# Merging the first two blocks of a fused decoder step: rows loaded ahead of the conditioning weights, rows split by pairs of conditioning steps, six products grown tile by tile

## The chip, the core and the metric

The kernel runs on one core of a Trainium2 chip. The metric is the device time of one execution in microseconds (us). The median of three runs of the kernel before is 2386.09 us (2381.39 to 2388.67). The core has a matrix engine (TensorE, PE in the rows; its weight loads are PEld), a vector engine (DVE), a scalar engine (ACT), GpSimd (POOL) and a queue engine (SP) that here only issues transfers. Each engine works through its own list of instructions in order and waits on counters (semaphores) that the others raise.

## What is computed

One inference step of a two-layer decoder, for a prompt of 1024 rows and 32 sample rows (8 sequences of 4), all 1024 wide, in float32. Only the beginning of layer 0 is touched by the change:

```python
mod = silu(c) @ w_mod[0] + b_mod[0]              # c: 9 conditioning vectors (1 prompt, 8 sample)
sh1, sc1, g1, sh2, sc2, g2 = split(mod, 6)       # six vectors of 1024 for each c
h = x * rsqrt(mean(x * x) + 1e-6) * norm_mix_g   # over the 1024 columns of a row
h = h * (1 + sc1) + sh1
proj = h @ w_in                                   # queries, keys, values, indexer
```

Behind it stand the sparse attention, the output product, a squared-ReLU MLP, and the second layer with a pooling mixer and another MLP.

## The kernel before

**Layout.** The activations live transposed in SBUF: x is [128, 8, 1056], the 1024 columns of the model as 8 column tiles (index k) of 128 partitions, the 1056 rows (1024 prompt, 32 sample) along the free axis. Products take float32 accuracy from three products of rounded halves: a row tile is split in an upper half `hhi` and a rest `hlo`, a weight tile in `whi` and `wlo`, and `products` issues, for every k, whi×hhi, whi×hlo and wlo×hhi, each of 128x352 (a third of the rows, index c). A "unit" is one weight tile of 8x128x128: `load_unit` brings it into `wraw`, `split_unit_hi` rounds it on ACT (`whi`), `split_unit_lo` subtracts on POOL (`wlo`). There are two slots, for even and odd units.

**First block (L801 to L936).** SP issues the constants, the conditioning vectors, and then row tiles (`xrow`, 512 KB each, four buffers) and steps of `w_mod` (`mraw`, 1 MB each, four buffers) in turn. For each of nine row tiles PE transposes it (L859), ACT copies it to x (L889) and squares it (L895), and POOL adds the squares in three instructions (L904 to L906). The conditioning vector for layer 0 is made in steps of 256 columns: a product of the step's weights with silu(c) (`mod_product`, L440), a copy of the resulting rows by DVE (L927), a transposing product (`mod_turns`, L447) and the addition of the bias (`mod_bias`, L454). Eight steps give the shift (steps 0 to 3, column tiles 0 to 7 of sh1) and the scale (steps 4 to 7); `finish_mod` (L463) then folds the gains in. PE ends the block with the mean squares of the rows (`norm_tensor`, L617).

**Second block (L938 to L1095).** A barrier of all engines parts the blocks. ACT issues a spill of x to memory (L986, L987), then takes the square root (L624); DVE makes diagonal matrices of the roots (L641); PE spreads them over all partitions in PSUM (`norm_spread`, L650). Then `split_rows_vector` and `split_rows_scalar` make the halves of the rows in 24 pieces, for c in 0..2 and k in 0..7: DVE scales (L695), ACT shifts and rounds (L703), DVE subtracts (L724). The six products `FIRST` (units 0 and 1, the values; three thirds of the rows each) run behind them, each over all eight k before the next begins, PE waiting for the pieces by `norm_rows`. A product that is complete raises `down_ready`. Units 2 to 8 follow, three products each, with twelve further conditioning steps between them (`MOD_AFTER`). ACT's upper half of unit 2 waits for `down_ready` 5, since product 5 of the six, (0, 2), is the last that reads slot 0.

From there PE runs one product behind the other to the end of the block.

Of the kernel before, what the change touches and what calls it, by code (L numbers as in the profile page):

```python
# [14 lines left out]
D = 1024  # L15
SEQ = 1024
NB = 8
# [126 lines left out]
def hybrid_step(nc, x_prompt, x_sample, cache_k, cache_v, cache_kidx, state_pool, page_table, c_prompt, c_sample,  # L144
# [3 lines left out]
    with ctx:  # L148
# [51 lines left out]
        mraw = put("mraw", [P, 4, KT8, 256])  # L200
        xrow = put("xrow", [P, 4, D])
# [6 lines left out]
        mrow = put("mrow", [P, 2, 256])  # L208
        assert mrow.manual_sbuf_range[1] <= s1
# [57 lines left out]
        assert mrow_q.manual_sbuf_range[1] <= n1  # L267
# [62 lines left out]
        xrow_in = [sem(f"xrow_in{i}") for i in range(4)]  # L330
        mraw_in = [sem(f"mraw_in{i}") for i in range(4)]
# [22 lines left out]
        mraw1_in = [sem(f"mraw1_in{i}") for i in range(8)]  # L354
# [56 lines left out]
        MOD_LIST = ([(0, m) for m in range(M_FIRST)] + [(1, m) for m in range(MOD_STEPS)]  # L411
# [13 lines left out]
        MOD_SLOT = ([n % 3 for n in range(M_PROJ)] + [3 + n % 2 for n in range(M_INDEX)]  # L425
                    + [5 + n % 3 for n in range(M_SELECT + M_REST)])

        def load_mod1(sp, n):

            load_mod_step(sp, M_FIRST + n, MOD_HOME[MOD_SLOT[n]][:, :, :], mraw1_in[MOD_SLOT[n]])  # L430

        def mod1_landed(pe, n):
            pe.wait_ge(mraw1_in[MOD_SLOT[n]], 16 * MOD_SLOT[:n + 1].count(MOD_SLOT[n]))
            return MOD_HOME[MOD_SLOT[n]]
# [67 lines left out]
        def norm_rows(pe, sn):  # L502
            def ready(c, k):
# [5 lines left out]
                if c == 2 and k == 0:  # L509
                    pe.wait_ge(hs_done, sn + 1)  # L510
# [47 lines left out]
        T_BASE = (0, 25, 50)  # L558
        H_BASE = (0, 25, 42)
        L_BASE = (0, 24, 40)  # L560
# [239 lines left out]
        NH = M_FIRST  # L800
        with nc.Block() as block:  # L801
            @block.sync
            def _(sp):
# [4 lines left out]
                def load_mod(n):  # L808
                    if n >= 4:
                        sp.wait_ge(mod_mm, n - 3)  # L810
                    load_mod_step(sp, n, mraw[:, n % 4], mraw_in[n % 4])

                def load_x(i):
                    if i >= 4:
                        sp.wait_ge(xt_ready, i - 3)
                    src = x_prompt[0, i * P:(i + 1) * P, :] if i < TILES else x_sample.rearrange("b t d -> (b t) d")
                    sp.dma_start(xrow[0:src.shape[0], i % 4, :], src).then_inc(xrow_in[i % 4], 16)
# [3 lines left out]
                for n in range(2):  # L821
                    load_mod(n)
# [6 lines left out]
                for i in range(2, 4):  # L829
                    load_x(i)  # L830
                    load_mod(i)
                for i in range(4, TILES + 1):
                    load_x(i)
                    if i < NH:
                        load_mod(i)
                for u in range(2):
                    load_unit(sp, u, raw8(u % 2), dsa_w_in[0, :, u_in_cols(u)].rearrange(
                        "(k p) c -> p k c", p=P), first=True)

            @block.tensor  # L840
            def _(pe):
                pe.wait_ge(cst_in, 16)
                pe.wait_ge(crow_in, 32)
                for k in range(KT8):
                    ins = pe.transpose(bank(6)[:, 9 * k:9 * k + 9], crow[0:9, k * P:(k + 1) * P], ident_of(9))
                ins.then_inc(crow_t, 1)
                pe.wait_ge(vrow_in, 80)
                pe.transpose(bank(7)[:, 0:48], vrow[0:48, 0, :], ident_of(48)).then_inc(gains_t, 1)
                pe.transpose(bank(7)[:, 128:224], vrow[0:96, 1, :], ident_of(96)).then_inc(gains_t, 1)
                pe.wait_ge(csil_done, 1)  # L850
                pe.wait_ge(gains_done, 2)

                def tile_of_x(i):
                    pe.wait_ge(xrow_in[i % 4], 16 * (i // 4 + 1))
# [1662 lines left out]
```

## Time and profile before

| what | us |
|---|---|
| median of 3 runs | 2386.09 |
| lowest, highest | 2381.39, 2388.67 |
| the profiled execution: its own time | 2383.11 |
| its span | 2381.4 |
| PE busy | 2237.2 (94%) |
| DVE, ACT, POOL busy | 1011.1, 777.1, 633.9 |
| granted TensorE clock, mean of the span | 0.972 of full |
| moved by DMA | 170.31 MB, mean 72 GB/s |

PE is busy for 94% of the span. Over the 40 slices of the page its busy tenths are 5, 9, 9, 8, 8, 9, 9, 5 in the first eight and mostly 9 behind them; DMA's tenths are 8, 4, 5, 4, 4, 6, 4, 4 in the first eight. The granted clock (PEclk) has two levels in these rows, 1.00 (2.4 GHz) and 0.50 (1.2 GHz); a mean in between says that a stretch holds both. A row of the views gives a line of the kernel, an engine, an operation and its tiles, and in brackets how long the engine stood idle before it and what ended that.

### The profile page before, as it was taken

The numbers are of one execution on the slowest core, as the hardware profiler recorded it, in microseconds if no ns is written. First come the engines' busy times: TensorE is split into PE (matmuls) and PEld (weight loads), VectorE is DVE, ScalarE is ACT, GpSimd is POOL, SyncE is SP. The second block draws the span as 40 slices with busy tenths as digits, with TensorE's granted clock in tenths as the row PEclk, the third lists the DMA queues.
The fourth block names the chain that finished last, engine by engine and source line by source line (L and its number), as shares of the span: only waits on it lengthen the run. The fifth ranks groups of instructions, "written<-read, shape, count | busy, mean of one in ns | idle before, by whom it ended". The sixth has DMA issues, their size and how long they took to land. (4 is left out here: it accounts for less than half of the span.)

```text
span 2381.4 us, 37312 instructions
## 1 busy us (share of the span) xinstructions
PE 2237.2 (94%) x13854; PEld 2058.8 (86%) x13854; DVE 1011.1 (42%) x2500; ACT 777.1 (33%) x1410; POOL 633.9 (27%) x387
## 2 busy tenths in 40 slices
PE   5998899589989999999999999889999999999997
PEld 4885488345578999999999999878999999999996
DVE  2425788776435433233233233456332332332335
ACT  4204577655534312212212212444112122122123
POOL 4110111257736222222222222441222222222223
PEclk8998999789999999999999999999999999999999
DMA  8454464400033111111111112101111111111111
GB/s 307 133 169 139 143 212 145 141 19 1 1 126 88 45 54 45 44 44 45 52 44 44 44 45 73 35 13 35 52 45 44 44 49 48 44 44 44 49 39 73
DMA packets 208671, 170.31 MB, mean 72 GB/s; under 512 B 14478, under 2 KB 202110, under 8 KB 208566
## 3 DMA queue, kind: packets, MB, share of 16 engines
q1 hardware_dynamic: 201917, 154.64, 20.9%
q10 hardware_dynamic: 4160, 8.65, 1.0%
q0 software_dynamic: 2496, 5.77, 0.9%
q8 instruction: 56, 0.92, 0.2%
q14 instruction: 42, 0.34, 0.0%
HBM read 155.85 MB, written 11.64 MB: 70 GB/s over the span
## 5 line engine op out<-in xcount | busy, mean ns | idle before, releaser
L523 PE MATMUL pair<-hhi,whi 128*128 128x352 f32 x2184 | 717.1, 328 | 33.3 <-DVE hlo L724 8.8
L524 PE MATMUL pair<-hlo,whi 128*128 128x352 f32 x2184 | 705.6, 323 | 0.0
L525 PE MATMUL pair<-hhi,wlo 128*128 128x352 f32 x2184 | 705.4, 323 | 0.0
L2137 POOL TENSOR_TENSOR wlo<-wraw,whi 128x1024 fp32r<-128x1024 f32 x127 | 304.6, 2399 | 1145.9 <-ACT whi L2087 1144.7
L523 PE MATMUL pair<-hidh,whi 128*128 128x352 f32 x1536 | 495.9, 323 | 0.0
L524 PE MATMUL pair<-hidl,whi 128*128 128x352 f32 x1536 | 493.1, 321 | 0.0
L525 PE MATMUL pair<-hidh,wlo 128*128 128x352 f32 x1536 | 492.6, 321 | 0.0
L535 DVE SCALAR_TENSOR_TENSOR x<-pair,mod,x 128x352 f32<-128x352 f32 (+1 forms) x432 | 247.3, 572 | 515.5 <-PE pair L525 514.5
L523 PEld LDWEIGHTS pair<-hhi,whi 128*128 128x128 f32 x2184 | 413.1, 189 | 44.4 <-issue 24.1
L524 PEld LDWEIGHTS pair<-hlo,whi 128*128 128x128 f32 x2184 | 414.1, 190 | 0.4
L525 PEld LDWEIGHTS pair<-hhi,wlo 128*128 128x128 f32 x2184 | 412.6, 189 | 0.5
L2087 ACT ACTIVATE whi<-wraw 128x1024 fp32r<-128x1024 f32 x126 | 132.6, 1053 | 609.6 <-PE pair L525 609.6
L2189 DVE TENSOR_TENSOR squ<-relu 128x352 f32<-128x352 f32 x192 | 101.5, 529 | 496.7 <-ACT relu L2095 496.6
L524 PEld LDWEIGHTS pair<-hidl,whi 128*128 128x128 f32 x1536 | 288.9, 188 | 0.0
L523 PEld LDWEIGHTS pair<-hidh,whi 128*128 128x128 f32 x1536 | 288.7, 188 | 0.0
L525 PEld LDWEIGHTS pair<-hidh,wlo 128*128 128x128 f32 x1536 | 288.1, 188 | 0.0
L2095 ACT ACTIVATE relu<-pair 128x352 f32<-128x352 f32 x192 | 89.0, 464 | 472.0 <-PE pair L525 472.0
L493 POOL TENSOR_TENSOR wlo<-wraw,whi 128x1024 fp32r<-128x1024 f32 x36 | 88.9, 2472 | 280.6 <-ACT whi L489 280.6
L1875 POOL TENSOR_SCALAR ss<-ss,small 128x128 f32<-128x128 f32 (+7 forms) x64 | 118.4, 1853 | 82.3 <-DVE small L1882 81.8
L2193 DVE TENSOR_TENSOR hidl<-squ,hidh 128x352 fp32r<-128x352 f32 x192 | 100.8, 525 | 21.1 <-DVE squ L2189 1.9
L2097 ACT ACTIVATE hidh<-relu 128x352 fp32r<-128x352 f32 x192 | 95.8, 499 | 6.1
L1451 ACT ACTIVATE junk_a<-score,cand 128x1024 f32<-128x1024 f32 (+2 forms) x93 | 83.9, 902 | 42.5 <-DVE cand L1532 30.7
(276 smaller groups left out, 1968.6 us busy)
## 6 DMA issues: line engine op xcount, KB each, us to landing
wraw<-in_w_up_dram SPq DMA_DIRECT2D x64, 512.0 KB, 3.9
wraw<-in_w_down_dram SPq DMA_DIRECT2D x64, 512.0 KB, 3.4
mraw_i<-in_w_mod_dram SPq DMA_DIRECT2D x20, 1024.0 KB, 7.1
mraw_q<-in_w_mod_dram SPq DMA_DIRECT2D x12, 1024.0 KB, 5.1
mraw<-in_w_mod_dram SPq DMA_DIRECT2D x8, 1024.0 KB, 9.1
wraw<-in_dsa_w_in_dram SPq DMA_DIRECT2D x16, 512.0 KB, 6.0
mraw_w<-in_w_mod_dram SPq DMA_DIRECT2D x8, 1024.0 KB, 5.2
wraw<-in_dsa_w_o_dram SPq DMA_DIRECT2D x16, 512.0 KB, 4.0
```

The source lines that it names most:

```text
L493: pool.tensor_tensor(wlo[:, slot, :], wraw[:, slot, :], whi[:, slot, :], ALU.subtract).then_inc(lo_ready, 1)
L523: pe.matmul(out, a, hi[:, kr, r], start=(n == 0), stop=False)
L524: pe.matmul(out, a, lo[:, kr, r], start=False, stop=False)
L525: last = pe.matmul(out, b, hi[:, kr, r], start=False, stop=(n == len(ks) - 1))
L535: ins = dve.scalar_tensor_tensor(out=xs, in0=ps[:, 0:n], scalar=mod[:, layer, gate + d, 0:1], in1=xs, op0=ALU.mult, op1=ALU.add)
L1875: pool.tensor_scalar(ss[:, n % SR, 0:L], ss[:, n % SR, 0:L], small[:, 12 + n % SR:13 + n % SR], None, ALU.mult).then_inc(prob_done, 1)
L2087: act.activation(whi[:, slot(k), :], wraw[:, slot(k), :], ACT.Copy).then_inc(hi_ready, 1)
L2095: act.activation(relu[:, p % 3, :], up_bank(f, c, first)[:, 0:CW], ACT.Relu).then_inc(up_empty, 1)
L2097: act.activation(hidh[:, f, c * CW:(c + 1) * CW], relu[:, p % 3, :], ACT.Square).then_inc(square_done, 1)
L2137: pool.tensor_tensor(wlo[:, slot(k), :], wraw[:, slot(k), :], whi[:, slot(k), :], ALU.subtract).then_inc(lo_ready, 1)
L2189: dve.tensor_tensor(squ[:, p % 3, :], relu[:, p % 3, :], relu[:, p % 3, :], ALU.mult).then_inc(hid_square, 1)
L2193: dve.tensor_tensor(hidl[:, f, c * CW:(c + 1) * CW], squ[:, p % 3, :], hidh[:, f, c * CW:(c + 1) * CW], ALU.subtract).then_inc(hid_ready, 1)
```

## The change

The first two blocks become one, and five things move.

1. SP issues all nine row tiles ahead of the first conditioning step; `xrow` has six buffers. The conditioning steps of layer 0 use the three buffers `mraw_q`, so step n waits for product n−3. The order of steps (`MOD_LIST`) becomes scale, shift, scale, shift: steps 2i and 2i+1 complete column tiles 2i and 2i+1, "pair" i.
2. The roots are copied from PSUM to a tile `root0` in SBUF by ACT, for all rows.
3. The rows are split tile by tile (1024 rows in one instruction, through `tt2`): `pair_scaled`, `pair_upper`, `pair_lower`, and `pair_samples` for the 32 sample rows.
4. The six products grow side by side in six PSUM banks: `grow(k)` adds, for column tile k, the 18 matmuls of all six. PE does the steps of the next pair (`first_steps(i + 1)`) ahead of the growth of pair i.
5. The spill of x and the barrier: ACT issues the spill behind the last rows' upper halves, and the barrier between the blocks is gone.

The diff, cut to what matters here:

```diff
-        MOD_LIST = ([(0, m) for m in range(M_FIRST)] + [(1, m) for m in range(MOD_STEPS)]
+        MOD_LIST = ([(0, m) for i in range(M_FIRST // 2) for m in (M_FIRST // 2 + i, i)] + [(1, m) for m in range(MOD_STEPS)]
...
+        def pair_scaled(dve, k):
+            if k >= 2:
+                dve.wait_ge(lo_done, k - 1)
+            dve.scalar_tensor_tensor(out=tt2[:, k % 2, :], in0=x[:, k, 0:SEQ], scalar=mod[:, 0, 8 + k, 0:1],
+                                     in1=root0[:, 0:SEQ], op0=ALU.mult, op1=ALU.mult).then_inc(t_ready, 1)
...
@@ sync
+                for i in range(2, TILES + 1):
+                    load_x(i)
+                for n in range(3):
+                    load_mod1(sp, n - M_FIRST)
+                    if n == 1:
+                        for u in range(2):
+                            load_unit(...)
+                for n in range(3, M_FIRST):
+                    sp.wait_ge(mod_mm, n - 2)
+                    load_mod1(sp, n - M_FIRST)
@@ tensor
+                def first_steps(i):
+                    for n in (2 * i, 2 * i + 1):
+                        weights = mod1_landed(pe, n - M_FIRST)
...
+                        mod_product(pe, bank(M_BANK[n % 2]), weights)
+                    for n in (2 * i, 2 * i + 1):
+                        pe.wait_ge(mod_row, n + 1)
+                        mod_turns(pe, bank(M_BANK[n % 2])[:, 256:512], mrow_q[:, n % 2, :])
+                def grow(k):
+                    pe.wait_ge(lo_done, k + 1)
+                    pe.wait_ge(hs0_done, k // 2 + 1)
+                    for u, c in FIRST:
...
+                        pe.matmul(out, wh, hhi[:, k, r], start=(k == 0), stop=False)
+                        pe.matmul(out, wh, hlo[:, k, r], start=False, stop=False)
+                        ins = pe.matmul(out, wl, hhi[:, k, r], start=False, stop=(k == KT8 - 1))
+                        if k == KT8 - 1:
+                            ins.then_inc(down_ready, 1)
...
+                first_steps(0)
...
+                norm_tensor(pe, 0)
...
                 norm_spread(pe, 0)
+                pe.wait_ge(root0_copied, 2)
                 pe.wait_ge(hi_ready, 2)
                 pe.wait_ge(lo_ready, 2)
-                for u, c in FIRST:
-                    products(...)
+                for i in range(PAIRS):
+                    if i + 1 < PAIRS:
+                        first_steps(i + 1)
+                    grow(2 * i)
+                    grow(2 * i + 1)
@@ scalar
-                act.dma_start(... x_out ...)
                 norm_root(act, 0)
+                act.activation(root0[:, 0:SEQ], wide(3), ACT.Copy).then_inc(root0_copied, 1)
+                act.activation(root0[:, SEQ:ROWS], bank(5)[:, 0:NS], ACT.Copy).then_inc(root0_copied, 1)
                 part(0)
                 part(1)
-                split_rows_scalar(act, 0, 0, 0)
+                for i in range(PAIRS):
+                    pair_upper(act, 2 * i)
+                    pair_upper(act, 2 * i + 1)
...
+                act.dma_start(... x_out ...)
                 part(2)
@@ vector
+                for i in range(PAIRS):
+                    k, more = 2 * i, i + 1 < PAIRS
+                    pair_scaled(dve, k)
+                    pair_scaled(dve, k + 1)
+                    pair_samples(dve, i)
+                    if more:
+                        take_row(k + 2)
+                    pair_lower(dve, k)
+                    if more:
+                        take_row(k + 3)
+                    pair_lower(dve, k + 1)
...
+                    if more:
+                        take_bias(k + 2)
+                        take_bias(k + 3)
+                        scales(i + 1)
```

How the instructions stand now. On ACT, around the norm, before (L624 is the root, L489 the upper halves of units 0 and 1, L703 the shifted rows):

```order
L986 DMA out_dram<-x 128x8x1024
L987 DMA out_dram<-x 1024x1x32
L624 ACT_TABLE_LOAD
L624 ACTIVATE ny<-nr 128x9 [waits nr_ready]
L489 ACTIVATE whi<-wraw 128x1024 [waits raw_in0]
L489 ACTIVATE whi<-wraw 128x1024 [waits raw_in1]
L703 ACTIVATE hhi<-tt,mod 128x352 [waits t_ready] x16
```

And on ACT in the changed kernel (L626 is the root, L1030 and L1031 the copies of the roots, L491 the upper halves, L820 the shifted rows):

```order
L626 ACT_TABLE_LOAD
L626 ACTIVATE ny<-nr 128x9 [waits nr_ready]
L1030 ACTIVATE root_123<-pair 128x1024 [waits root_mm]
L1031 ACTIVATE root_123<-pair 128x32
L491 ACTIVATE whi<-wraw 128x1024 [waits raw_in0]
L491 ACTIVATE whi<-wraw 128x1024 [waits raw_in1]
L820 ACTIVATE hhi<-tt_103,mod 128x1024 [waits t_ready] x2
```

The spill left its place ahead of the root, and the copies of the roots, which wait for the whole spread, came between the root and the upper halves of units 0 and 1.

On DVE in the changed kernel, the work of one pair that has a pair behind it (L810 scaled, L828 samples, L1083 the rows of a conditioning step, L815 lower, L1116 samples' lower, L456 bias):

```order
L810 SCALAR_TENSOR_TENSOR tt_103<-x,mod,root_123 128x1024 [waits lo_done,vchain]
L810 SCALAR_TENSOR_TENSOR tt_103<-x,mod,root_123 128x1024 [waits lo_done]
L828 TENSOR_TENSOR ts<-ts,mod 128x64
L828 TENSOR_TENSOR ts<-ts,mod 128x64 [waits vchain]
L1083 COPY mrow_q<-pair 128x256 [waits mod_t,mod_mm]
L815 SCALAR_TENSOR_TENSOR hlo<-tt_103,mod,hhi 128x1024 [waits hh_ready]
L1083 COPY mrow_q<-pair 128x256 [waits mod_t,mod_mm]
L815 SCALAR_TENSOR_TENSOR hlo<-tt_103,mod,hhi 128x1024 [waits hh_ready]
L1116 TENSOR_TENSOR hlo<-ts,hhi 128x2x32 [waits hh_ready]
L456 TENSOR_TENSOR mod<-pair,bmod 128x18 [waits mod_t] x2
L1091 SCALAR_TENSOR_TENSOR mod<-mod,gains 128x18 [waits mod_done]
```

Before, DVE's work for a piece of the rows was two instructions with no conditioning between them:

```order
L695 SCALAR_TENSOR_TENSOR tt<-x,mod,pair 128x352 [waits root_mm,lo_done]
L724 SCALAR_TENSOR_TENSOR hlo<-tt,mod,hhi 128x352 [waits hh_ready]
L695 SCALAR_TENSOR_TENSOR tt<-x,mod,pair 128x352 [waits root_mm,lo_done]
L724 SCALAR_TENSOR_TENSOR hlo<-tt,mod,hhi 128x352 [waits hh_ready]
L695 SCALAR_TENSOR_TENSOR tt<-x,mod,pair 128x352 [waits root_mm,lo_done]
```

The copy of a step's rows now stands between the scaled and the lower rows of the pair before it.

On PE in the changed kernel, from the spread (L652) to the first growth (L442 is the product of a step, L449 its turn, L927 to L929 the growth):

```order
L652 MATMUL pair<-diag,cst 128x128 x7
L652 MATMUL pair<-diag,cst 128x32
L442 MATMUL pair<-mraw_q_121,csil 32x256 [waits mraw1_in2,lo_ready,mod_done,hi_ready,root0_copied]
L442 MATMUL pair<-mraw_q_121,csil 32x256 x7
L442 MATMUL pair<-mraw_q_119,csil 32x256 [waits mod_done,mraw1_in0]
L442 MATMUL pair<-mraw_q_119,csil 32x256 x7
L449 MATMUL pair<-cst,mrow_q 128x9 [waits mod_row]
L449 MATMUL pair<-cst,mrow_q 128x9
L449 MATMUL pair<-cst,mrow_q 128x9 [waits mod_row]
L449 MATMUL pair<-cst,mrow_q 128x9
L927 MATMUL pair<-hhi,whi 128x352 [waits hs0_done,lo_done]
L928 MATMUL pair<-hlo,whi 128x352
```

Before, the first product stood directly behind the spread:

```order
L650 MATMUL pair<-diag,cst 128x128 [waits diag_ready]
L650 MATMUL pair<-diag,cst 128x128 x7
L650 MATMUL pair<-diag,cst 128x32
L523 MATMUL pair<-hhi,whi 128x352 [waits lo_done,lo_ready,hi_ready]
L524 MATMUL pair<-hlo,whi 128x352
```

Two products and two turns of the conditioning came between the spread and the first growth, and the wait for both halves of units 0 and 1 stands on the first of them.

## Rows read from the trace of the kernel before

**Rows 1.** Windows: start:end, length, engines busy (instructions), granted clock, DMA share, GB/s.
```profile
0.00:42.00 42.00, 25.03 (x242) 17.44 (x242) 6.31 (x21) 18.61 (x20) 19.66 (x28) 1.00 0.98 342
42.00:57.80 15.80, 8.24 (x39) 7.98 (x38) 5.83 (x13) 5.31 (x8) 6.53 (x5) 0.50 0.54 203
```

**Rows 2.** The tile xrow, issue to landing.
```profile
DMA to landing us min/median/max: 4.7/5.8/11.2
```

**Rows 3.** Timeline, row tiles: start, duration, engine, line, operation, [idle before].
```profile
2.04 0.83 SPq L817 DMA_DIRECT2D xrow<-in_x_prompt_dram  x2
...
15.48 1.94 PE L859 MATMUL pair<-cst,xrow 128*128 128x128 f32 x8 [0.51 <-issue]
...
19.65 1.27 POOL L904 TENSOR_TENSOR sqx<-sqx 128x512 f32<-128x512 f32 x1 [19.06 <-ACT sqx L895]
...
31.15 1.28 POOL L904 TENSOR_TENSOR sqx<-sqx 128x512 f32<-128x512 f32 x1
...
33.73 1.27 POOL L904 TENSOR_TENSOR sqx<-sqx 128x512 f32<-128x512 f32 x1
...
42.43 0.45 POOL L904 TENSOR_TENSOR sqx<-sqx 128x128 f32<-128x128 f32 x1 [0.45 <-ACT sqx L895]
...
43.75 3.97 PE L617 MATMUL pair<-cst,acc 128*128 128x1 f32 x18 [1.54 <-POOL acc L906]
```

**Rows 4.** Timeline, the norm here and at the second layer's first norm.
```profile
48.04 0.17 DVE L632 TENSOR_SCALAR nv<-pair 128x9 f32<-128x9 f32 x1 [5.07 <-PEq L801]
...
49.23 1.28 ACT L624 ACT_TABLE_LOAD   x1 [6.87 <-issue]
...
52.79 4.05 PE L650 MATMUL pair<-diag,cst 128*128 128x128 f32 x18 [5.07 <-DVE diag L641]
...
1519.16 0.17 DVE L632 TENSOR_SCALAR nv<-pair 128x9 f32<-128x9 f32 x1 [3.02 <-PEq L2036]
...
1521.87 4.05 PE L650 MATMUL pair<-diag,cst 128*128 128x128 f32 x18 [3.04 <-DVE diag L641]
1525.96 1.02 ACT L2254 ACTIVATE root_sb<-pair 128x1024 f32<-128x1024 f32 x1 [6.14 <-PE pair L650]
```

**Rows 5.** Timeline, the first block's norm to the first products: POOL, DVE, PE.
```profile
51.38 1.36 DVE L641 TENSOR_TENSOR diag<-cst,nz 128x1152 f32<-128x1152 f32 x1
...
51.75 5.51 POOL L493 TENSOR_TENSOR wlo<-wraw,whi 128x1024 fp32r<-128x1024 f32 x2 [8.14 <-ACT whi L489]
...
56.38 1.26 DVE L724 SCALAR_TENSOR_TENSOR hlo<-tt,mod,hhi 128x352 fp32r<-128x352 f32 x1
...
57.79 0.63 PE L523 MATMUL pair<-hhi,whi 128*128 128x352 f32 x1 [0.96 <-DVE hlo L724]
...
58.06 0.57 DVE L724 SCALAR_TENSOR_TENSOR hlo<-tt,mod,hhi 128x352 fp32r<-128x352 f32 x1
```

**Rows 6.** DVE by line and shape: busy us, mean ns of one, idle before.
```profile
L2392 DVE SCALAR_TENSOR_TENSOR tt<-x,mod,root_sb 128x1024 f32<-128x1024 f32 x8 | 10.1, 1279 | 5.2 <-ACT root_sb L2254 5.2
L1079 DVE COPY mrow_q<-pair 128x256 f32<-128x256 f32 x12 | 5.1, 424 | 5.1 <-PE pair L440 5.1
```

**Rows 7.** Timeline, the product of one conditioning step.
```profile
23.61 1.07 PE L440 MATMUL pair<-mraw,csil 128*32 128x256 f32 x16
```

**Rows 8.** Windows of PE: start:end, length, busy (instructions), clock, DMA share, GB/s.
```profile
72.20:74.40 2.20, 0.00 (x0) 1.00 0.00 0
76.00:79.00 3.00, 3.00 (x12) 0.50 0.00 0
82.00:88.00 6.00, 6.00 (x39) 1.00 0.00 1
```

**Rows 9.** Timeline, from the fifth of the six products to unit 2.
```profile
85.35 0.52 DVE L1059 COPY vt<-pair 128x352 f32<-128x352 f32 x1 [1.75 <-PE pair L525]
...
86.89 2.40 POOL L493 TENSOR_TENSOR wlo<-wraw,whi 128x1024 fp32r<-128x1024 f32 x1 [29.63 <-ACT whi L489]
...
89.39 0.40 PE L523 MATMUL pair<-hhi,whi 128*128 128x352 f32 x1 [0.26 <-issue]
```

More of the change, by code:

```diff
@@ L353, in hybrid_step @@
         q_moved = [sem(f"q_moved{i}") for i in range(2)]
-        mraw1_in = [sem(f"mraw1_in{i}") for i in range(8)]
+        mraw1_in = [sem(f"mraw1_in{i}") for i in range(3)]
         x_out, x_in, kts1_done = sem("x_out"), sem("x_in"), sem("kts1_done")
@@ L937, in hybrid_step @@
-        MOD_AFTER = {8 + n * 3 // 2: n for n in range(M_PROJ)}
-        with nc.Block() as block:
-            @block.sync
-            def _(sp):
-                for n in range(2):
-                    load_mod1(sp, n)
+                for n in range(3):
+                    load_mod1(sp, n - M_FIRST)
+                    if n == 1:
+                        for u in range(2):
+                            load_unit(sp, u, raw8(u % 2), dsa_w_in[0, :, u_in_cols(u)].rearrange(
+                                "(k p) c -> p k c", p=P), first=True)
@@ new lines, in _ @@
+            @block.gpsimd
+            def _(pool):
+                for i in range(TILES + 1):
+                    n = P if i < TILES else NS
+                    pool.wait_ge(sqx_ready, i + 1)
+                    s = sqx[:, i % 2, :, 0:n]
+                    chain(pool, pool.tensor_tensor(s[:, 0:4, :], s[:, 0:4, :], s[:, 4:8, :], ALU.add), "p", pchain)
+                    chain(pool, pool.tensor_tensor(s[:, 0:2, :], s[:, 0:2, :], s[:, 2:4, :], ALU.add), "p", pchain)
+                    pool.tensor_tensor(acc_rows[:, i * P:i * P + n], s[:, 0, :], s[:, 1, :],
+                                       ALU.add).then_inc(acc_done, 1)
+                for u in range(U_Q):
+                    split_unit_lo(pool, u, u % 2)
@@ new lines, in take_bias, with scales @@
+                def take_bias(n):
+                    mod_bias(dve, n, bank(M_BANK[n % 2])[:, 256:512])
+                def scales(i):
+                    dve.wait_ge(mod_done, 2 * i + 2)
+                    a = mod[:, 0, 8 + 2 * i:10 + 2 * i, :]
+                    chain(dve, dve.scalar_tensor_tensor(out=a, in0=a, scalar=1.0, in1=gains[:, 2 * i:2 * i + 2]
+                                                        .unsqueeze(2).to_broadcast([P, 2, 9]),
+                                                        op0=ALU.add, op1=ALU.mult), "v", vchain)
@@ new lines, in _ @@
+                for n in range(2):
+                    take_row(n)
+                for n in range(2):
+                    take_bias(n)
+                scales(0)
+                norm_diagonals(dve, 0)
+                dve.wait_ge(root0_copied, 2)
+                chain(dve, dve.tensor_tensor(ts[:], x[:, :, SEQ:ROWS], root0[:, SEQ:ROWS].unsqueeze(1)
+                                             .to_broadcast([P, KT8, NS]), ALU.mult), "v", vchain)
+                for i in range(PAIRS):
[9 more added lines that the diff above has]
+                    pair_lower(dve, k + 1)
+                    dve.wait_ge(hh_ready, 3 * i + 3)
+                    dve.tensor_tensor(hlo[:, k:k + 2, SEQ:ROWS], ts[:, k:k + 2], hhi[:, k:k + 2, SEQ:ROWS],
+                                      ALU.subtract).then_inc(hs0_done, 1)
+                    if more:
+                        take_bias(k + 2)
+                        take_bias(k + 3)
+                        scales(i + 1)
```

287 lines of the change are left out of this document (131 added, 156 removed).

## The prediction

> **What bounds the kernel now.** I read the windows first, then the timeline of each engine. The windows show three stages ahead of unit 2. Up to 42 us the transfer engines are full: DMA share 0.98 at 342 GB/s, PE busy 25 of 42 us [rows 1]. Then comes the norm, a chain through all engines with PE at the lower clock, 0.50 [rows 1], to the first product at 57.79 [rows 5]. Then the six products, up to unit 2 at 89.39 [rows 9]. Behind it PE's busy tenths on the page are 8 and 9 to the end of the block, and nothing of the code there changes in order or in size. So the change is worth what it moves the start of unit 2, and I look for that one time.
>
> **How the durations are used.** They come from the profiled execution: span 2381.4 us, own time 2383.1, which is 3.0 below the median of the three runs, 2386.1. I sum against 2383.1 and add 3.0 at the end. One measurement of this kernel tells about 0.3%, 7.2 us, from no change.
>
> **1. Rows in first.** The first row tile is issued at 2.04 [rows 3]; the shortest landing is 4.7 us [rows 2], so it is there at 6.75. Before, PE began it at 15.48, because it waited for the gains and biases, and POOL's first addition started 4.17 us later, at 19.65 [rows 3]. With the same 4.17 us POOL now starts at 10.9. POOL then sets the pace: its additions for a tile begin 33.73 − 31.15 = 2.58 us apart [rows 3], more than PE's 1.94 (even at that slower size) or ACT's two instructions. Eight tiles end at 10.9 + 20.6 = 31.5; the sample tile takes 43.75 − 42.43 = 1.32 to the mean squares [rows 3]. They start at 32.85 instead of 43.75: 10.9 us gained. The tiles themselves are 4.7 MB, at 342 GB/s 14 us, so the transfers keep up. The first pair's two steps of 1 MB are there by about 23 and are worked off while POOL still adds: free.
>
> **2. Norm.** From the start of L617 to the start of the spread it took 52.79 − 43.75 = 9.04 us. Two things go. ACT's table load stood behind the issues of the spill, at 49.23; now it has no wait and ACT is idle ahead of it. At the second layer, where nothing stands before the root, L632 to L650 took 1521.87 − 1519.16 = 2.71 us against 52.79 − 48.04 = 4.75 here [rows 4]: 2.0 gained. The barrier stood between 47.72 (L617's end) and 48.04; about 0.2 of that goes. So the spread runs from 32.85 + 6.8 = 39.65 to 43.7, with its 4.05 us [rows 4].
>
> **3. Root copy and lower halves: where the gain is spent.** Before, DVE began to scale from PSUM while the spread was still running. Now ACT's copy of 1.02 us waits for the whole spread [rows 4], and a second, small one follows (0.2, by the smallest ACT instructions): roots in SBUF at 44.95. Worse, the upper halves of units 0 and 1 stand behind these copies on ACT, about 1.0 each (the size of the root copy), and POOL's lower halves behind them, and PE takes nothing further until both lower halves are there. Before, those were made during the spread and ended at 51.75 + 5.51 = 57.26, just ahead of the first product [rows 5].
>
> POOL and DVE also meet. The row at 56.38 shows a subtraction of 1.26 us beside POOL's lower half, which ended at 57.26; the same instruction took 0.57 at 58.06 [rows 5]. Of the two lower halves, which together took 5.51 where one alone takes 2.40 [rows 5, 9], the first began while DVE's L641 ran to 51.38 + 1.36 = 52.74. So each waits for the other to end. Scaling from `root0` has all its tensors in SBUF, where before it read the roots in PSUM. Played through: DVE multiplies the samples (0.4) and scales tile 0 (about 1.2) to 46.65; POOL, asking since 46.0, works to 48.9; DVE scales tile 1 to 50.0; POOL ends the second lower half at 52.25. PE starts the products of steps 2 and 3 at 52.3. Without the meeting it would be 50.3, so this is 1.9 us, bounded by 0 and by one whole instruction of POOL, 2.4.
>
> The Trainium skill states the same in "SBUF — State Buffer", section "SBUF: two separate sides": the port pair that DVE and GpSimd share is an exclusive lock, also for a DVE operation with two SBUF inputs, and the loser blocks for the whole instruction. By that rule the sum is the one given here, without it 1.9 us less; the rows of this trace agree with the rule.
>
> **4. The first growth.** PE has stood idle since 43.7; in this trace the level was 0.50 through the norm [rows 1], and a step's product takes 1.07 us at full clock [rows 7]; at the lower one up to twice that, and by the matmuls of part 5 1.8 times. I take 1.94. Product of step 2 ends at 54.25, of step 3 at 56.15. DVE: copy of row 2 (0.42 [rows 6]) to 54.75, lower of tile 0 (1.2: L2392 has the shape, 1.28 with 0.08 overlapped [rows 6]) to 55.95, copy of row 3 to 56.6, lower of tile 1 to 57.85, samples 0.25. Growth, which waits for the samples' part of the pair, starts at 58.2. Before, the first product began at 57.79. **The 12.9 us of parts 1 and 2 are gone, with 0.4 lost.**
>
> **5. The growth.** Each pair is 36 matmuls. Less two that straddle an edge, 37 in 6 us at full clock and 10 in 3 at 0.50 [rows 8] make 0.16 and 0.30 us each, so 5.8 us a pair at full clock. The first pair meets the slower level for part of it: 0.9 more, 6.7 (between 5.8 and 10.8). Between the growths of pairs 0 and 1, and 1 and 2, DVE and PE wait for each other in turn: the product of the next step can only run when PE has done the growth, DVE's copy of its rows waits for it, the two lowers stand behind that copy, and the growth waits for them. Product 1.07, copy 0.42, lower 1.2, copy 0.42, lower 1.2, samples 0.2, six hand-overs of some 0.05: 4.75 us, twice. The last pair has no steps behind it, and DVE's 6.2 us for it lie beside the growth of pair 2 (5.8): 0.5. End: 58.2 + 6.7 + 4.75 + 5.8 + 4.75 + 5.8 + 0.5 + 5.8 = 92.3. Before it was 89.39 − 0.26 = 89.13 [rows 9], with the same 144 matmuls.
>
> **6. Unit 2.** Before, product 5 of the six was complete 3.9 us ahead of product 6, and in that time ACT and POOL made unit 2: 85.35 to 89.39, 4.04 us, hidden but for 0.26 [rows 9]. Grown side by side, product 5 ends only 3 matmuls, 0.48 us, before product 6. So 4.04 − 0.48 = 3.6 us are open, and unit 2 starts at 95.9. Behind an idle stretch of 2.2 us the clock stood at 0.50 for at least 3 us [rows 8]: 10 matmuls or a few more at 0.14 extra, 1.5 us. I add that once, behind the 3.6: 97.4 in effect. The spill of x (4.2 MB) now begins at about 86 and lies beside units 2 and 3, whose weights were loaded earlier: nothing.
>
> **Sum.** 97.4 − 89.4 = 8.0 us slower: 2383.1 + 8.0 = 2391.1, and 2394 against the median.
>
> **Rivals.**
> *Not slower: the clock stays up and covers it.* PE now works on row tiles from 7 us. If the level is 1.00 in the norm, PE's parts of it take as little as half: L617 2.0 less, the spread 2.0, the two step products 1.8; the first growth loses its 0.9, and the stall ahead of unit 2 does not cost 1.5. Together 8.2: unit 2 starts where it did, 2386. With half of them the sum is +4, 2390, within 0.3%. It decides from 1 us of these on. For it: the mean level was 1.00 up to 42 us. Against it: the whole norm was at 0.50 [rows 1], and row tiles paced by POOL leave PE idle for 0.6 us or more of every 2.58. Chance 0.31.
>
> *Slower by more: the clock falls in each gap.* Two falls of 1.5 make +11, 2397; at 0.50 through all four pairs it is 36 × 0.14 = 5.0 more for the last three and 4.1 for the first, +27, 2413. Against it: in the gaps PE has some 3 of 4.75 us of work. Chance 0.18 for +11 or more. The Trainium skill, "TensorE: Matmul & The Clock Gate", section "HAM oscillation — how this bites in real kernels", describes a loop that stands idle between its bursts and starts each of them at the lower clock. By it the time would be that of this rival; the level behind the idle 2.2 us [rows 8] agrees with it.
>
> *A shorter way to the roots.* If POOL's pace does not bind and the mean squares start at 29, 4 us come off: 2390. Against it: POOL's additions stood end to end at 2.58 us. Chance 0.04, a time within 0.3%.
>
> *Faster: no gaps.* If the next pair's products ran ahead of the growth, the two gaps, 9.5 us, would be back, and with a clock that stays up the kernel would be 1.5 + 8.2 faster, 2376. The order of PE's list excludes the first. Chance 0.04.
>
> **How the numbers follow.** Forecast (+7.2 to +11) 0.43, more 0.18: slower by over 0.3% 0.61. Within 0.3% 0.31 + 0.04 = 0.35. Faster 0.04. The range holds 8 in 10: from 2386 (the clock rival whole) to 2402 (two falls, and a first pair that is slow throughout); the forecast's own is 2391 to 2398.
>
> **What would show it.** Right: L617 (now L619) starts at about 33; the first growth at about 58, behind two products of steps of 1.9 us; two gaps between growths of 4 to 5 us, each ended by DVE's lower; PE idle for about 3.5 us ahead of unit 2, released by POOL; one lower half on POOL longer than 3 us. Wrong: a first growth before 54, gaps under 3 us, or no idle time before unit 2; and a start of unit 2 at or before 89 in the changed trace would refute the whole.

## The result, and the profile after

| | median us | range | runs |
|---|---|---|---|
| before | 2386.22 | 2381.39 to 2389.52 | 14 |
| after | 2394.35 | 2389.11 to 2396.83 | 14 |

The ratio is 1.0035, with a 95% interval of 1.0026 to 1.0043: 8.1 us slower. The profiled execution of the changed kernel took 2392.03 us, its span is 2390.4, its mean granted clock 0.967 (before 0.972).

First the windows of the changed kernel (start:end, length, busy time of PE, PEld, DVE, ACT and POOL, granted clock, DMA share, GB/s), against [rows 1]:

```profile
0.00:33.80 33.80, 18.25 (x122) 14.26 (x123) 3.06 (x11) 19.35 (x21) 20.51 (x31) 0.81 0.95 322
33.80:59.00 25.20, 13.47 (x77) 11.24 (x77) 13.32 (x18) 5.69 (x8) 6.26 (x2) 0.57 0.14 46
```

The mean squares start 9.9 us earlier, but the chain from them to the first growth is now 25.2 us long instead of 14.0. The timeline shows what fills it (start, duration, engine, line, operation, [idle before]); it answers to [rows 3 to 5]:

```profile
7.75 4.24 PE L904 MATMUL pair<-cst,xrow 128*128 128x128 f32 x24 [2.02 <-DMA xrow<-in_x_prompt_dram]
...
11.95 1.27 POOL L1057 TENSOR_TENSOR sqx<-sqx 128x512 f32<-128x512 f32 x1 [11.36 <-ACT sqx L1009]
...
33.82 3.97 PE L619 MATMUL pair<-cst,acc 128*128 128x1 f32 x18 [2.92 <-POOL acc L1059]
...
40.71 4.02 PE L652 MATMUL pair<-diag,cst 128*128 128x128 f32 x18 [2.92 <-DVE diag L643]
44.77 1.02 ACT L1030 ACTIVATE root<-pair 128x1024 f32<-128x1024 f32 x1 [6.21 <-PE pair L652]
...
45.77 2.00 ACT L491 ACTIVATE whi<-wraw 128x1024 fp32r<-128x1024 f32 x2
...
46.38 4.58 DVE L810 SCALAR_TENSOR_TENSOR tt<-x,mod,root 128x1024 f32<-128x1024 f32 x2
46.90 6.26 POOL L495 TENSOR_TENSOR wlo<-wraw,whi 128x1024 fp32r<-128x1024 f32 x2 [13.23 <-ACT whi L491]
47.70 1.15 ACT L820 ACTIVATE hhi<-tt,mod 128x1024 fp32r<-128x1024 f32 x1
50.88 2.63 DVE L828 TENSOR_TENSOR ts<-ts,mod 128x64 f32<-128x64 f32 x2
50.99 1.15 ACT L820 ACTIVATE hhi<-tt,mod 128x1024 fp32r<-128x1024 f32 x1 [2.14 <-DVE tt L810]
```

The lower halves on POOL end at 53.16. PE waits for them, then for two conditioning products, before it may grow anything:

```profile
53.37 3.64 PE L442 MATMUL pair<-mraw_q,csil 128*32 128x256 f32 x32 [8.64 <-issue]
56.94 1.88 PE L449 MATMUL pair<-cst,mrow_q 128*128 128x9 f32 x8
58.97 0.63 PE L927 MATMUL pair<-hhi,whi 128*128 128x352 f32 x1
...
66.19 1.93 PE L442 MATMUL pair<-mraw_q,csil 128*32 128x256 f32 x32
...
69.34 0.61 PE L449 MATMUL pair<-cst,mrow_q 128*128 128x9 f32 x4 [0.67 <-DVE mrow_q L1083]
70.76 0.40 PE L927 MATMUL pair<-hhi,whi 128*128 128x352 f32 x1 [0.81 <-DVE hlo L1116]
...
78.23 1.93 PE L442 MATMUL pair<-mraw_q,csil 128*32 128x256 f32 x32
...
82.80 0.63 PE L927 MATMUL pair<-hhi,whi 128*128 128x352 f32 x1 [0.81 <-DVE hlo L1116]
...
99.07 0.40 PE L525 MATMUL pair<-hhi,whi 128*128 128x352 f32 x1 [3.20 <-issue]
...
112.26 1.07 PE L442 MATMUL pair<-mraw_q,csil 128*32 128x256 f32 x16
```

The two gaps (66.19 to 70.76, 78.23 to 82.80) and the 3.20 us ahead of unit 2 are there. The last row, the first conditioning product behind this stage, is the mark that I compare all kernels by. Before it stood at

```profile
101.15 1.07 PE L440 MATMUL pair<-mraw_q,csil 128*32 128x256 f32 x16
```

so the changed kernel is 11.1 us late there. Three windows of PE's clock show what the prediction's main case didn't hold:

```profile
72.00:75.00 3.00, 3.00 (x12) 3.00 (x11) 1.87 (x4) 2.44 (x3) 0.00 (x0) 0.51 1.15 351
...
82.00:86.00 4.00, 3.20 (x12) 3.23 (x13) 3.90 (x10) 1.56 (x2) 0.00 (x0) 0.57 0.47 164
...
100.00:102.00 2.00, 2.00 (x9) 2.00 (x8) 0.00 (x0) 0.00 (x0) 1.30 (x1) 0.50 0.91 202
```

The clock fell behind both gaps too, not only behind the stall. Of the 11.1 us, about 2 come back later: matching instructions of VectorE stand 12.1 us apart at 450 us of the kernel before, 9.7 at 490 and 9.4 at the end.

### The profile page after: what moved, and what is told of

The parts are those of the page before. It is cut to its first block and busy times, and to the rows that moved or that the text cites. A ratio compares the mean times of both kernels' runs of the same rounds, so it can differ in the third digit from the quotient of the medians.

```text
span 2390.4 us, 37247 instructions
## 1 busy us (share of the span) xinstructions
PE 2244.1 (94%) x13854; PEld 2066.1 (86%) x13854; DVE 1015.2 (42%) x2474; ACT 773.0 (32%) x1399; POOL 634.3 (27%) x387
## 5 line engine op out<-in xcount | busy, mean ns | idle before, releaser
L525 PE MATMUL pair<-hhi,whi 128*128 128x352 f32 (+1 forms) x2136 | 699.4, 327 | 31.7 <-issue 10.3
L526 PE MATMUL pair<-hlo,whi 128*128 128x352 f32 (+1 forms) x2136 | 689.3, 323 | 0.0
L527 PE MATMUL pair<-hhi,wlo 128*128 128x352 f32 (+1 forms) x2136 | 689.1, 323 | 0.0
L525 PEld LDWEIGHTS pair<-hhi,whi 128*128 128x128 f32 (+1 forms) x2136 | 403.2, 189 | 40.5 <-issue 26.0
L526 PEld LDWEIGHTS pair<-hlo,whi 128*128 128x128 f32 (+1 forms) x2136 | 404.1, 189 | 0.4
L527 PEld LDWEIGHTS pair<-hhi,wlo 128*128 128x128 f32 (+1 forms) x2136 | 403.0, 189 | 0.5
L2162 ACT ACTIVATE hidh<-relu 128x352 fp32r<-128x352 f32 x192 | 95.9, 499 | 6.1
```

The costliest lines, as they stand in the source:

```text
L525: pe.matmul(out, a, hi[:, kr, r], start=(n == 0), stop=False)
L526: pe.matmul(out, a, lo[:, kr, r], start=False, stop=False)
L527: last = pe.matmul(out, b, hi[:, kr, r], start=False, stop=(n == len(ks) - 1))
L2162: act.activation(hidh[:, f, c * CW:(c + 1) * CW], relu[:, p % 3, :], ACT.Square).then_inc(square_done, 1)
```

## The experiments

The ratios are to the kernel before on the same chip. The last column is the distance of the step's product, in the one profiled execution, from the 101.15 above; the mean squares alone start at 33.34 to 34.06 us in the profiles of the changed kernel and its variants, so 0.7 us of such a distance says nothing.

| kernel | ratio to before | 95% | median us | product at | against before |
|---|---|---|---|---|---|
| after | 1.0035 | 1.0026 to 1.0043 | 2394.35 | 112.26 | +11.1 |
| after, profiled again | one run | | 2400.78 | 109.25 | +8.1 |
| unit 0 first | 1.0019 | 1.0006 to 1.0033 | 2390.62 | 109.80 | +8.7 |
| lowers first | 1.0018 | 1.0008 to 1.0028 | 2389.35 | 103.95 | +2.8 |
| halves early | 1.0008 | 0.9996 to 1.0020 | 2387.19 | 103.34 | +2.2 |
| root from PSUM | 1.0022 | 1.0011 to 1.0034 | 2390.42 | 106.22 | +5.1 |
| before, stores late | 0.9986 | 0.9974 to 0.9998 | 2383.30 | 99.22 | −1.9 |
| three together | 0.9977 | 0.9965 to 0.9988 | 2382.28 | 96.56 | −4.6 |
| three, mixed order | 0.9968 | 0.9957 to 0.9979 | 2379.37 | 97.07 | −4.1 |

### Unit 0 first in the last pair

```diff
-                    grow(2 * i)
-                    grow(2 * i + 1)
+                    if i + 1 < PAIRS:
+                        grow(2 * i, GROWN)
+                        grow(2 * i + 1, GROWN)
+                    else:
+                        for u in range(2):
+                            for k in (2 * i, 2 * i + 1):
+                                grow(k, GROWN[3 * u:3 * u + 3])
...
-                                  (down_ready, 5 if u == 2 else 3 * (u - 1)) if u >= 2 else None)
+                                  (down_ready, 3 * (u - 1)) if u >= 2 else None)
```

`GROWN` is the six products with unit 0's three in front.

> Changed kernel, but for the last pair (tiles 6 and 7) the three products of unit 0 grow first and the three of unit 1 behind them, and the upper half of unit 2 waits for the third product instead of the fifth. Theory (the stall ahead of unit 2 is ACT and POOL making its halves, because product 5 ends 0.48 us before product 6): slot 0 is free 18 matmuls, 2.9 us, before the end, so PE's 3.2 us idle ahead of unit 2 shrink to 0.8 or less, and the lower clock behind them (1.4 us) goes too: 2.4 to 3.8 us less, 2390.5 to 2392. Rival (unit 2's weights or the PSUM copies hold PE): the idle time stays at 3.2 and the time at 2394.3.

```profile
95.56 2.38 POOL L495 TENSOR_TENSOR wlo<-wraw,whi 128x1024 fp32r<-128x1024 f32 x1 [42.62 <-ACT whi L491]
...
98.03 0.40 PE L525 MATMUL pair<-hhi,whi 128*128 128x352 f32 x1 [0.82 <-issue]
```

The stall went from 3.20 to 0.82 us, and in the window behind it the clock stays up:

```profile
98.00:104.00 6.00, 5.96 (x37) 6.00 (x38) 0.52 (x1) 0.37 (x1) 2.40 (x1) 1.00 0.97 255
```

From unit 2's start to the step's product it took 109.80 − 98.03 = 11.77 us, in the changed kernel 112.26 − 99.07 = 13.19. So the slow level behind the stall costs 1.4, and the side-by-side order of the last pair 2.4 + 1.4 = 3.8 in all. The product itself stands only 2.5 us earlier, because the growths of this profile were 1.3 us longer: the first took 8.6 us instead of 7.2, and the clock fell behind both gaps here too. The ratio fell by 0.0016, also 3.8 us, but its interval is wide.

### Lower halves first

```diff
-                    if more:
-                        take_row(k + 2)
                     pair_lower(dve, k)
-                    if more:
-                        take_row(k + 3)
                     pair_lower(dve, k + 1)
...
                     if more:
+                        take_row(k + 2)
+                        take_row(k + 3)
```

> Changed kernel, but DVE does both lower halves and the samples of a pair before it copies the rows of the next steps. Theory (the two gaps of 4.6 us between growths are DVE's two lowers and two copies behind PE's product): the lowers then lie beside the growth ahead of them, a gap is two products, one copy and one turn or two, about 3.0 us; two gaps make 3 us and the first growth begins some 0.4 earlier: 3.4 less, 2391. Rival (the gaps are held by the transfers of the steps or the turns): gaps stay at 4.6 and the time at 2394. If the shorter idle time also keeps the clock up, 3 us more come off: 2388.

```profile
63.80 1.93 PE L442 MATMUL pair<-mraw_q,csil 128*32 128x256 f32 x32
65.66 1.23 PE L449 MATMUL pair<-cst,mrow_q 128*128 128x9 f32 x8
66.74 0.41 PE L927 MATMUL pair<-hhi,whi 128*128 128x352 f32 x1
```

No idle time is left between the growths: 2.94 us from the end of one to the start of the next, all of it products and turns, instead of 4.57. That is 1.6 a gap, 3.3 together. The first growth gains by the order too. It begins 4.27 us behind the start of the step products, instead of 5.60, because DVE's lower halves no longer stand behind its copies. In the changed kernel's second profile (below), whose step products ran as fast as here (3.23 and 3.25 us), it was 5.41, so 1.1 of this is the order's and 0.2 the level's. The window over all growths:

```profile
58.00:88.00 30.00, 29.61 (x225) 26.59 (x224) 21.79 (x39) 7.95 (x10) 0.00 (x0) 1.00 0.88 310
```

The clock is 1.00 throughout, and the product stands 8.3 us earlier than in the changed kernel. Some 4.4 of them are the order's, 1.1 and 3.3. The others go with the level: 1.3 in the first growth, which took 5.9 here instead of 7.2, 2.4 in the two growths behind the gaps, and 0.4 in the step products and behind the stall, less 0.2 for a later start of the stage. Gaps without idle time kept the level in all three kernels that have them, but with idle time it was kept in three profiles out of five, so that the order keeps it up is not shown. The ratio fell by 0.0017, 4.1 us, near the order's part.

### Weight halves ahead of the norm

```diff
+                part(0)
+                part(1)
                 norm_root(act, 0)
...
                 act.activation(root0[:, SEQ:ROWS], bank(5)[:, 0:NS], ACT.Copy).then_inc(root0_copied, 1)
-                part(0)
-                part(1)
```

> Changed kernel, but ACT makes the upper halves of units 0 and 1 before the square root, so that POOL makes the lower halves during the norm. Theory (the gain of the early rows is lost because PE waits for both lower halves behind the root copies): PE's step products begin when the roots are in SBUF, at 46 instead of 53.4, and the first growth begins at 53 instead of 59: 6 less, 2388. Rival (the first growth is set by DVE's scaling or by the steps' transfers): the first growth at 57 or later, less than 2 us.

```profile
33.61 4.65 POOL L495 TENSOR_TENSOR wlo<-wraw,whi 128x1024 fp32r<-128x1024 f32 x2
...
45.92 3.64 PE L442 MATMUL pair<-mraw_q,csil 128*32 128x256 f32 x32 [1.20 <-ACT root L1033]
...
46.36 2.48 DVE L810 SCALAR_TENSOR_TENSOR tt<-x,mod,root 128x1024 f32<-128x1024 f32 x2
...
52.57 0.40 PE L927 MATMUL pair<-hhi,whi 128*128 128x352 f32 x1 [0.81 <-DVE hlo L1116]
```

POOL makes the lower halves beside the mean squares. With nothing of POOL beside it, DVE's two scalings take 2.48 us instead of 4.58, PE starts the step products 7.45 us earlier, and the growth 6.40 earlier (52.57 against 58.97). This one order on ScalarE was the largest single cost of the change, and the ratio fell by 0.0027, also 6.4 us. The gaps stayed (60.09 to 64.66 is 4.57), but here the clock did not fall behind them:

```profile
64.60:70.50 5.90, 5.84 (x36) 5.74 (x36) 3.10 (x6) 2.45 (x3) 0.00 (x0) 1.00 1.12 364
```

That is why the product stands 8.9 us earlier and not 6.4.

### First pair scaled from the roots in PSUM

```diff
         def pair_scaled(dve, k):
             if k >= 2:
                 dve.wait_ge(lo_done, k - 1)
+            else:
+                dve.scalar_tensor_tensor(out=tt2[:, k % 2, :], in0=x[:, k, 0:SEQ], scalar=mod[:, 0, 8 + k, 0:1],
+                                         in1=wide(3), op0=ALU.mult, op1=ALU.mult).then_inc(t_ready, 1)
+                return
...
                 pe.wait_ge(root0_copied, 2)
+                pe.wait_ge(t_ready, 2)
```

> Changed kernel, but the first pair is scaled with the roots read from PSUM, as before the change; all else in its place (PE's step products also wait for these two scalings). Theory (DVE and POOL wait for each other when all of DVE's tensors are in SBUF): POOL's two lower halves take 4.8 us instead of 6.26, DVE's two scalings 2.5 instead of 4.58, and the first growth begins 1.5 earlier: 2392.8. Rival (POOL's length is its own): lower halves 6.2, first growth at 59, 2394.3.

```profile
45.90 2.47 DVE L811 SCALAR_TENSOR_TENSOR tt<-x,mod,pair 128x1024 f32<-128x1024 f32 x2
46.43 4.66 POOL L495 TENSOR_TENSOR wlo<-wraw,whi 128x1024 fp32r<-128x1024 f32 x2 [13.23 <-ACT whi L491]
...
48.29 2.88 DVE L832 TENSOR_TENSOR ts<-ts,mod 128x64 f32<-128x64 f32 x2
...
51.45 3.64 PE L442 MATMUL pair<-mraw_q,csil 128*32 128x256 f32 x32 [7.19 <-DVE ts L832]
```

The same scaling beside the same POOL instructions, with one operand in PSUM: DVE 2.47 instead of 4.58, POOL 4.66 instead of 6.26. Only the two small operations on the samples, whose inputs are all in SBUF, now meet POOL: 2.88 us for work that takes 0.47 when POOL is idle. The step products start 1.92 us earlier; 0.48 of this was there before the meeting (the root copy began at 44.29 instead of 44.77), so 1.44 are left, where the prediction had 1.9. By POOL alone, 6.26 less 4.66, the meeting costs 1.6. The two do not slow each other evenly: in the changed kernel ACT takes the first scaled tile at 47.70, 1.3 us behind the start of DVE's scaling, as when POOL is idle, and the second only at 50.99, so DVE's second scaling stood waiting. The ratio fell by 0.0013, 3.1 us, with an interval too wide to tell that from 1.4. The product stands 6.0 us earlier; the other 4.1 go mainly with the level, since in this profile the first growth took 5.9 us and the clock fell behind neither gap. The Trainium skill states the rule in "SBUF — State Buffer", section "SBUF: two separate sides": DVE and GpSimd exclude each other for whole instructions where the DVE operation has two SBUF inputs. This pair of kernels agrees with it: with two SBUF inputs the scaling waits, and with one of its inputs in PSUM it does not.

### The changed kernel profiled again

The kernel is the same, word for word.

> The changed kernel itself, profiled once more. In its first profile the clock is granted at 0.50 in 72 to 75 and 82 to 86, behind two gaps of 4.57 us, while two experiments with gaps of 4.57 and 4.56 us kept 1.00 there. Theory A: the falls belong to the kernel's order in time, and the second profile has them in the same places within 0.5 us. Theory B: they differ from run to run, and a run without them has the step's first product at about 109.2 instead of 112.26, so that the median of the changed kernel holds only part of their 3 us.

```profile
59.00:63.00 4.00, 4.00 (x17) 4.00 (x16) 2.65 (x4) 2.44 (x3) 0.00 (x0) 0.57 0.89 299
66.00:70.50 4.50, 3.11 (x41) 1.98 (x40) 3.34 (x7) 0.00 (x0) 0.00 (x0) 1.00 0.48 149
70.50:76.50 6.00, 5.92 (x36) 5.74 (x36) 3.13 (x7) 2.45 (x3) 0.00 (x0) 1.00 1.12 366
...
81.00:93.00 12.00, 11.80 (x72) 11.46 (x72) 8.12 (x16) 2.96 (x4) 0.00 (x0) 1.00 0.76 302
...
97.00:101.00 4.00, 4.00 (x17) 4.00 (x17) 0.00 (x0) 0.00 (x0) 1.30 (x1) 0.60 0.97 278
```

Theory B: the falls differ from run to run. The gaps are the same (4.56), the clock stays at 1.00 behind them, and only the first growth and the stretch behind the 3 us stall are slow, as the prediction's main case had it. The product stands at 109.25, 8.1 us late. The growths behind the gaps take 5.93 and 11.80 us here, against 7.47 and 13.07, so the two extra falls cost 1.5 and 1.3 us in the first profile. The first growth takes 7.48, and unit 2 starts at 96.07; the prediction said 6.7 and 95.9. The Trainium skill says of the clock in "TensorE: Matmul & The Clock Gate", section "Part 1: The HAM clock gate (the "warmup" mystery)", that the same kernel meets a different number of slow matmuls from run to run, and says it of a kernel's start. The two profiles show such a difference some 70 us behind the start.

This execution as a whole took 2400.78 us, 6.4 above the median. It shows why one profile can't settle a few us: the distance to before grew from 10.5 to 17.4 us between 1500 and 1600, where nothing was changed. There the rows of the kernel before, and then of this execution, are:

```profile
1540.00:1560.00 20.00, 18.14 (x141) 17.52 (x141) 12.16 (x19) 12.06 (x16) 2.61 (x1) 1.00 0.19 53
```

```profile
1540.00:1560.00 20.00, 16.58 (x95) 15.97 (x96) 8.54 (x16) 11.52 (x12) 4.96 (x2) 0.69 0.19 51
```

### The kernel before, with its stores behind the norm

```diff
-                act.dma_start(y_prompt[0].rearrange("(k p) c -> p k c", p=P), x[:, :, 0:SEQ]).then_inc(x_out, 16)
-                act.dma_start(spill_s, x[:, :, SEQ:ROWS]).then_inc(x_out, 16)
                 norm_root(act, 0)
                 part(0)
                 part(1)
                 split_rows_scalar(act, 0, 0, 0)
+                act.dma_start(y_prompt[0].rearrange("(k p) c -> p k c", p=P), x[:, :, 0:SEQ]).then_inc(x_out, 16)
+                act.dma_start(spill_s, x[:, :, SEQ:ROWS]).then_inc(x_out, 16)
                 part(2)
```

> The kernel before, with ScalarE's two stores of x issued behind the first halves of unit 1 instead of between the barrier and the norm: part 2's step on its own (rows 4: table load at 49.23, 1.19 after the reciprocal). Theory of the prediction: the table load comes ahead of the reciprocal and the spread of the roots starts 2.0 us earlier (50.8 instead of 52.79), so the first product of unit 0 at 55.8 and the kernel 2.0 us under before: ratio 0.9992. Rival: nothing, because unit 0's lower halves on GpSimd or the loads of the raw weights hold the first product where it is: ratio 1.0000. Second rival: the halves of ScalarE come later by the two issues and the first product moves back by up to 1: ratio 1.0004.

```profile
44.65 3.97 PE L617 MATMUL pair<-cst,acc 128*128 128x1 f32 x18 [1.66 <-POOL acc L906]
...
48.90 1.28 ACT L624 ACT_TABLE_LOAD   x1 [5.67 <-PEq L801]
...
52.47 4.03 PE L650 MATMUL pair<-diag,cst 128*128 128x128 f32 x18 [3.84 <-DVE diag L641]
```

From the mean squares to the spread it now takes 7.82 us instead of 9.04: 1.22 of the 2.0 that part 2 gave the table load are the two issues. The other 0.8 needs the barrier gone as well: here the load begins right behind the barrier, at 48.90. ACT's root follows the end of DVE's reciprocal by 2.07 us in the kernel before, by 0.84 here, and by 0.04 in the changed kernel, where both are gone and the distance is 40.71 − 33.82 = 6.89. This execution's row tiles ended 0.9 later, so that its first product, at 57.47, came only 0.3 earlier than before; the rest of the 1.9 at the step's product is a clock that stayed up (1.00 from 76 to 79) behind a wait of 2.3 us inside the six products, where it fell before [rows 8]. The time is 3.3 us lower by the median ratio, with an interval of 0.5 to 6.2. This holds the 1.2, and also the 2.0 expected; the theory was right in direction, and too large by the part that belongs to the barrier.

### The three together

The edits of "unit 0 first", "lowers first" and "halves early" in one kernel.

> The changed kernel with the three edits that each gave time alone: the weight halves of units 0 and 1 before the norm on ScalarE, the lower halves of a pair before the copies of the next products on VectorE, the last pair growing unit 0 first. In the traces of the three alone the first product of the next conditioning step behind this stage stood 8.9, 8.3 and 2.4 us earlier than in the changed kernel (112.26), which is 11.1 later than before (101.15). Theory: the early halves keep their 6.4 at the first growth less 1.1 because the copies now come behind the lowers of the first pair too; the two later pairs lose their gap of 4.57 down to the 2.9 of products and turns, 3.3 together, and the fall of the clock behind them, 3; unit 2's stall is 0.8 instead of 3.2, with the clock up behind it, 2.4 or more. That puts the step's product at 97 to 99, 2 to 4 us ahead of before, and the median at 2383 (2381 to 2386), ratio 0.9988. Rival: the savings share a cover (the conditioning loads, which step 4 to 7 wait for), the growth then waits for data, and the sum is no better than the best of them, 2387, ratio 1.0005.

```profile
45.52 3.64 PE L442 MATMUL pair<-mraw_q,csil 128*32 128x256 f32 x32 [1.20 <-ACT root L1039]
51.74 1.06 PE L449 MATMUL pair<-cst,mrow_q 128*128 128x9 f32 x8 [2.59 <-DVE mrow_q L1089]
52.66 0.58 PE L928 MATMUL pair<-hhi,whi 128*128 128x352 f32 x1
...
84.94 0.40 PE L525 MATMUL pair<-hhi,whi 128*128 128x352 f32 x1 [0.86 <-issue]
```

The product stands at 96.56, 4.6 us ahead of before, and the ratio is 0.9977. In ratios the savings add: the three alone gave 0.0016 + 0.0017 + 0.0027 = 0.0060, together 0.0058, each within some 0.001. The rival, a shared cover that leaves 1.0005, falls. The places of the product don't add (2.5 + 8.3 + 8.9 = 19.7 against 15.7), because the same slow stretches of the first profile count in more than one of them. Early rows grown by pairs gain, then, and the three orders cost more than that gain. This one profile also shows how little a single execution tells: by matching instructions of VectorE, 4.9 of its lead are gone between 1500 and 1550 us, where nothing was changed.

### The three, the first pair in the old order

```diff
+                    if i == 0:
+                        take_row(k + 2)
                     pair_lower(dve, k)
+                    if i == 0:
+                        take_row(k + 3)
                     pair_lower(dve, k + 1)
...
                     if more:
-                        take_row(k + 2)
-                        take_row(k + 3)
+                        if i > 0:
+                            take_row(k + 2)
+                            take_row(k + 3)
```

> As the three together, but the first pair keeps the order of copies and lower halves of the changed kernel, and only the second and third pair take their lower halves first. Theory: in the first pair TensorE's turns stand between the products and the growth, so a late copy of the products' rows delays the growth by 1.1; with the old order there it starts at 52.6 and the whole is 1 us under the three together: 2382. Rival: no difference between the two (the loads or the last pair set the end).

```profile
49.34 0.61 PE L449 MATMUL pair<-cst,mrow_q 128*128 128x9 f32 x4 [1.77 <-DVE mrow_q L1089]
50.86 1.02 PE L449 MATMUL pair<-cst,mrow_q 128*128 128x9 f32 x4 [0.91 <-DVE mrow_q L1089]
52.28 0.63 PE L928 MATMUL pair<-hhi,whi 128*128 128x352 f32 x1 [0.40 <-DVE hlo L1122]
```

From the step products (45.63 here, 45.52 there) to the growth it takes 6.65 us, as in "halves early", against 7.14 with the three alone: 0.5 better, not 1.1. The step's product is at 97.07, 0.5 later, because this profile's first growth was longer (8.4 us at a mostly low clock, against 7.5). The medians differ by 2.9 us, but the intervals of the ratios overlap, so the order of the first pair is not settled. This is the fastest kernel of the study: 2379.37 us, ratio 0.9968 to before.

## Why the prediction came out

The time was 2394 forecast and 2394.35 measured. By its own steps, with the first profile of the changed kernel:

- **Part 1.** Mean squares at 33.82, forecast 32.85: 9.9 us gained instead of 10.9. The first row tile reached PE at 7.75, not 6.75, with a wait for its DMA: the shortest landing of a row tile was 5.5 us in this trace, not the 4.7 of [rows 2]. POOL followed PE by 4.20 us, as before.
- **Part 2.** 6.89 us to the spread, forecast 6.8. The experiment on the kernel before splits the gain.
- **Part 3.** From the spread to the step products 12.66 us, forecast 12.65. The steps as played through hold: from the start of the spread, tile 1 was scaled after 10.25 us, forecast 10.35, and POOL's second lower half was ready after 12.45, forecast 12.6. Over-sized was only the share called the meeting, 1.9 against 1.6: the time without it, 50.3, leaves POOL 4.3 us for two lower halves that take 4.66. The order of halves behind roots was the largest loss, 6.4 at the first growth.
- **Part 4.** 5.60 us to the first growth, forecast 5.9. It starts 1.2 later than before [rows 5], forecast 0.4: this is the 1.0 of part 1, less 0.3 here. DVE's last instruction for the pair ends 0.15 us ahead of the growth here (58.82) as in the second profile (58.39 and 58.54), so it is DVE that PE waits for, as forecast; here PE's turns end just then too.
- **Part 5.** Gaps of 4.57 twice, forecast 4.75. The growths took 7.2 and 7.5, and 13.1 for the last two; forecast 6.7, 5.8 and 12.1. In the second profile they took 7.5, 5.9 and 11.8, so only the first was under-sized, by 0.8.
- **Part 6.** 3.20 us of stall, forecast 3.6, and 1.4 of slow clock behind it, forecast 1.5.

Unit 2's own start was forecast at 95.9, and read at 99.07 and 96.07. The term that the main case lacked is the fall of the clock behind the gaps, which was held for a rival at +11. It happens in some executions and not in others. So the two cases of the prediction were not rivals: one kernel shows both. The sum of 8.0 hits the difference of medians, 8.1, more closely than its terms deserve. One profile stood at +11.1 at the end of the stage and +9.4 at the end of the kernel, the other at +8.1 and +18.6 (matching instructions of VectorE again), and what the stages behind add or return was not traced to a cause. The 2.4 us that come back between 450 and 490 us may not be the changed kernel's at all: "before, stores late" stands at −2.1 at 200 us, −0.3 at 450 and −2.6 at 490, and all are measured against the same one profile of the kernel before. So part of the close hit is luck.

The rival of a clock that stays up through the norm did not come. From the mean squares to the first growth the mean clock was 0.57, although PE transposed row tiles from 7.75 on. With PE busy for 15.2 of the 24.0 us from 9.8 to the mean squares, the level there was 0.73, and the whole stretch of the loads stood at 0.81, against 1.00 before.

## What to carry to other kernels

When work is moved ahead in time, look at every engine's list for what is still queued behind the chain's last step; here two weight halves on ScalarE, needing nothing of the norm, stood behind the root copies and cost 6.4 of the 12 us gained. Growing several accumulations side by side makes them all end together, so give the last round an order that completes first what the next stage waits for. Put a vector operation that runs beside GpSimd on an operand in PSUM where there is one, and let two or more profiles of one kernel speak before a few microseconds of clock are explained.

## What the runs showed of the hardware

- A vector operation with both tensor inputs in SBUF and a subtraction on GpSimd lengthen each other: 4.58 and 6.26 us together, 2.47 and 4.66 with one input in PSUM. Tiny ones suffer as much: two of 128x64 took 2.88 us instead of 0.47.
- Behind the same gap of 4.56 or 4.57 us, with PE busy for some 3 of it, the granted clock fell in one execution of the changed kernel and in "unit 0 first", behind both gaps each time, and stayed at 1.00 in the other execution, in "halves early" and in "root from PSUM". Where products and turns filled the gap without idle time (three kernels) it stayed at 1.00. A fall cost 1.3 to 1.6 us.
- Behind the stall of 3.2 us, with PE wholly idle, the clock fell in every profile that had it (the changed kernel twice, and three experiments); behind 0.82 to 0.86 us it did not. Behind the 2.2 us of the kernel before it fell [rows 8], behind the same wait, 2.3 us, in "before, stores late" it stayed at 1.00.
